# A whole encoder layer on one core: the head stage and the output mixing in one block, router logits in column strips, turnings between the halves of a tile

## The diff under test

- `mixing` has no block of its own: its instructions follow those of `heads` on each engine, with its semaphores for the loads. Only single waits stand where the boundary stood. TensorE turns the first tile's merged heads before the last unit's values; ScalarE splits four eighths of the first weight half ahead of that; the last unit's write comes after the split weights on VectorE.
- The router's weights are padded from 20 to 32 columns and become the loaded side; the turned rows move. The 8 steps go to four strips of 32 partitions, ScalarE copies the strips, and one matmul with a summing matrix adds the four strips and turns the result back. The last tile keeps the old form.
- Turnings stand between a tile's two halves, the strips behind the second half; the sum of the strips comes one tile later. The residual is added half by half.
- The stores of zeros are let go in portions of five per tile. GpSimd's counters are made before the end of attention.

```diff
+STRIP = 32
 def heads(...):
@@ block.tensor
+                def turn_first_mixed():
+                    pe.wait_ge(opened, stuck[NU])
+                    pe.wait_ge(mixw["m_normed"], 1)
+                    for half in two:
+                        for j in range(4 * half, 4 * half + 4):
+                            mm = pe.transpose(score[:, 0, P * j:P * j + P], mixw["m2"][:, P * j:P * j + P], ident[:, :])
+                        mm.then_inc(mixw["m_turned"], 1)
...
+                    if x == NU:
+                        turn_first_mixed()
                     if 0 <= x - 1 < NU:
                         values(x - 1)
-                pe.wait_ge(opened, stuck[NU])
...
+                mix["tensor"](pe)
@@ block.scalar
+                    if x == NU - 1:
+                        mix["scalar_first"](act)
                     if x:
                         move(x - 1)
...
+                mix["scalar"](act)
@@ block.vector
-                for x in range(NU + 2):
+                for x in range(NU + 1):
...
+                mix["vector"](dve, lambda: write(NU - 1))
 def mixing(...):
-                def route(n):
+        def route_strips(n):
             if n == 0:
                 pe.wait_ge(w_scaled, 1)
-                    pe.wait_ge(h_copied, 2 * n + (1 if n == NT - 1 else 2))
+            pe.wait_ge(h_copied, 2 * n + 2)
+            wait(pe, parts_copied, n)
+            for k in range(KD):
+                rows = STRIP * (k % 4)
+                mm = pe.matmul(strips[rows:rows + STRIP, 0:P], w_r[:, k, :], hT[:, k, :], start=(k < 4), stop=(k >= 4),
+                               skip_group_check=True)
+            mm.then_inc(spread, 1)
+        def route_sum(n):
+            pe.wait_ge(parts_copied, n + 1)
             wait(pe, logits_ready, n)
+            pe.matmul(lg[:, 0:NG + NE], parts[:, :], collect[:, 0:NG + NE], start=True, stop=True).then_inc(routed, 1)
-                        mm = pe.matmul(lg[:, 0:NG + NE], hT[:, k, :], w_r[:, k, :], start=(k == 0), stop=(k == KD - 1))
-                for n in range(NT - 1):
-                    mix(n, 0)
-                    mix(n, 1).then_inc(mixed, 1)
-                    if n > 0:
-                        turn_rows(n - 1)
-                    turn_merged(n + 1)
-                    if n > 0:
-                        route(n - 1)
+        mix(0, 0).then_inc(half_mixed, 1)
+        mix(0, 1).then_inc(mixed, 1)
+        turn_merged(1)
+        for n in range(1, NT - 1):
+            mix(n, 0).then_inc(half_mixed, 1)
+            if n > 1:
+                route_sum(n - 2)
+            turn_rows(n - 1)
+            turn_merged(n + 1)
+            mix(n, 1).then_inc(mixed, 1)
+            route_strips(n - 1)
...
@@ scalar
+    def scalar_first(act):
+        act.wait_ge(mixw["w_out_loaded"][0], 16)
+        split(act, 0, range(0, 3))
+        def copy_parts(n):
+            act.wait_ge(spread, n + 1)
+            wait(act, routed, n)
+            act.activation(parts[:, :], strips[:, 0:P], ACT.Copy).then_inc(parts_copied, 1)
-                act.wait_ge(m_turned, 2)
-                copy_first(0)
-                split(0, range(0, 2))
-                copy_first(1)
-                split(0, range(2, KD))
-                split(1)
+        split(act, 0, (3,))
+        copy_first(0)
+        copy_first(1)
+        act.wait_ge(*mixw["heads_summed"])
+        split(act, 0, range(4, KD))
+        act.wait_ge(mixw["w_out_loaded"][1], 16)
+        split(act, 1)
         for n in range(NT + 1):
-                    if n > 0:
-                        row_scale(n - 1)
             if n + 1 < NT:
                 scale_heads(n + 1)
+            if n > 0:
+                row_scale(n - 1)
...
@@ vector
-                lower(0, (0,))
         lower_weights(0, range(0, 2))
+        lower(0, (0,))
+        lower_weights(0, (2,))
         lower(0, (1,))
+        lower_weights(0, range(3, KD))
         lower_weights(1)
         for n in range(NT + 1):
             if n + 1 < NT:
                 norm_merged(n + 1)
+            if n == 0:
+                write_last()
+                scale_router()
+            if n > 0:
+                norm_rows(n - 1)
+            if 1 < n < NT:
+                take_logits(n - 2)
             if n < NT:
-                        residual(n)
+                residual(n, 0)
+            if n == 0:
+                residual(n, 1)
             if n + 1 < NT:
                 lower(n + 1)
+            if 0 < n < NT - 1:
+                residual(n, 1)
...
@@ gpsimd
+        pool.wait_ge(*mixw["heads_weighed"])
         pool.memset(zeros[:, :], 0.0).then_inc(zero_made, 1)
...
         for j in range(4 * LEAST_PAIRS, 4 * PAIRS):
+            pool.wait_ge(h_ready, (j - 4 * LEAST_PAIRS) // 5 + 1)
             pool.dma_start(dram["grouped"][j * ROWS:(j + 1) * ROWS, :].rearrange("p (i n) -> p i n", i=4), spread)\
                 .then_inc(zeroed, 16)
```

More of the change, by code:

```diff
@@ L965, in _ @@
                     pool.memset(bias[u][0:HD, 0:nh, SEQ + HD:TOK], NEG).then_inc(bias_ready, 1)
+                pool.wait_ge(bias_ready, sum(1 for g in range(len(pairs)) if band(g)))
+                mix["gpsimd"](pool)
             @block.tensor
@@ L1119, in move @@
                         act.activation(oT[:, U % 2, :], op[:, U % 2, 0:P], ACT.Copy).then_inc(moved, 1)
[L1121 to L1122 removed]
+                for x in range(NU):
+                    mine = [G for G in range(piece0[x], piece0[x + 1]) if not by_dve[G]]
                     while mine and mine[0] < piece0[x] + 2:
@@ new lines, in mixing, with sync, load, tensor @@
+def mixing(nc, ctx, c, a, dram, merged, h, logits, released, mixw, x_stored, wg_raw, g_ple, counts, gate_loaded):
+    sb = lambda n, s, d=F32: ctx.enter_context(nc.sbuf_tensor("mix_" + n, s, d))
+    ps = lambda n, s: ctx.enter_context(nc.psum_tensor("mix_" + n, s, F32))
+    sem = lambda n: ctx.enter_context(nc.semaphore("mix_" + n))
+    two = range(2)
+    w_out, w_low, w_r, b_r, gmo, gff, gcol = (mixw[n] for n in ("w_out", "w_low", "w_r", "b_r", "gmo", "gff", "gcol"))
+    w_high = [sb(f"w_high{i}", [P, KD, 512], F32R) for i in two]
+    xr = sb("xr", [P, 2, D])
+    xn = sb("xn", [P, 2, D])
+    rest_m2 = sb("m2", [P, D])
+    m2 = [mixw["m2"]] + [rest_m2[:, :]] * (NT - 1)
+    pair_mT = [sb(f"mT{u}", [P, KD, P], F32R) for u in two]
+    pair_low = [sb(f"mT_low{u}", [P, KD, P], F32R) for u in two]
+    mT = [mixw["mT"]] + [pair_mT[n % 2][:, :, :] for n in range(1, NT)]
+    mT_low = [mixw["mT_low"]] + [pair_low[n % 2][:, :, :] for n in range(1, NT)]
+    hT = sb("hT", [P, KD, P])
+    sq = mixw["spare"][:, 0:D]
+    sm = mixw["sm"]
+    sh = sb("sh", [P, 2])
+    parts = sb("parts", [P, P])
+    collect = sb("collect", [P, STRIP])
+    zeros = mixw["spare"][0:ROWS, D:D + D // 4]
+    tm, tx = (mixw["score"][:, i, :].rearrange("p (u n) -> p u n", u=2) for i in two)
+    om = ps("om", [P, 2, 512])
+    lg = ps("lg", [P, 512])
+    strips = ps("strips", [P, 512])
+    x_loaded = [sem(f"x_loaded{u}") for u in two]
+    act_chain, m_scale, m_normed, m_turned = (mixw[n] for n in ("act_chain", "m_scale", "m_normed", "m_turned"))
+    row_chain = sem("row_chain")
+    w_scaled = sem("w_scaled")
+    m_copied = sem("m_copied")
+    m_lowered = sem("m_lowered")
+    w_split = sem("w_split")
+    w_lowered = sem("w_lowered")
+    mixed = sem("mixed")
+    h_ready = sem("h_ready")
+    h_scale = sem("h_scale")
+    h_turned = sem("h_turned")
+    h_copied = sem("h_copied")
+    x_normed = sem("x_normed")
+    spread = sem("spread")
+    parts_copied = sem("parts_copied")
+    routed = sem("routed")
+    logits_ready = sem("logits_ready")
+    half_mixed = sem("half_mixed")
+    half_ready = sem("half_ready")
+    counts_i = {n: sb(n + "_i", [P, w], mybir.dt.int32) for n, w in COUNTS}
+    iotas = sem("iotas")
+    zero_made = sem("zero_made")
+    zeroed = sem("zeroed")
+    def sync(sp):
+        def load(n):
+            wait(sp, h_ready, n - 1)
+            sp.dma_start(xr[:, n % 2, :], a["x"][n * P:n * P + P, :]).then_inc(x_loaded[n % 2], 16)
+        sp.wait_ge(*mixw["heads_turned"])
+        load(0)
+        load(1)
+        gv = a["w_ple_gate"].rearrange("(k p) n -> p k n", p=P)
+        sp.dma_start(g_ple[:, :], a["norm_ple_cols"]).then_inc(gate_loaded, 16)
+        for n in range(NT):
+            if n + 2 < NT:
+                load(n + 2)
+            if n in (2, 4):
+                i = n // 2 - 1
+                sp.dma_start(wg_raw[i], gv[:, :, 512 * i:512 * i + 512]).then_inc(gate_loaded, 16)
+            sp.wait_ge(x_normed, n + 1)
+            sp.dma_start(dram["x_rows"][n * P:n * P + P, :], xn[:, n % 2, :]).then_inc(x_stored[n % 2], 16)
+    def tensor(pe):
+        def turn(src, dst, ready, copied, n, done):
+            pe.wait_ge(ready, n + 1)
+            for half in two:
+                wait(pe, copied, 2 * (n - 1) + half + 1)
+                for j in range(4 * half, 4 * half + 4):
```

(212 more changed lines are left out.)

271 lines of the change are left out of this document (15 added, 256 removed).

## The computation

```python
def finish_layer(h, outs, p_i, g_mix_out, w_out, norm_ffn, w_rg, b_rg, w_re, b_re, ...):
    merged = jnp.concatenate([rms_norm(og.reshape(b, t, -1)) for og in outs], axis=-1)
    merged = (merged * g_mix_out).astype(h.dtype)
    h = h + merged @ w_out
    y = hier_moe(rms_norm(h, norm_ffn).reshape(b * t, D_MODEL), w_rg, b_rg, w_re, b_re, ...)
    ...

def hier_moe(x, w_rg, b_rg, w_re, b_re, ...):
    p_group = jax.nn.softmax(xf @ w_rg.astype(jnp.float32) + b_rg, axis=-1)
    e_logits = (xf @ w_re.astype(jnp.float32) + b_re).reshape(-1, N_GROUPS, EXPERTS_PER_GROUP)
    ...
```

## The kernel as it stood

| | |
|---|---|
| median of 3 runs | 1267.24 us (1261.49 to 1269.16) |
| the profiled execution's own time | 1266.51 us |
| its span | 1264.9 us |
| TensorE matmul busy | 1209.3 us (96%) |
| TensorE weight load busy | 955.3 us (76%) |
| VectorE busy | 607.9 us (48%) |
| ScalarE busy | 503.1 us (40%) |
| GpSimd busy | 128.9 us (10%) |

### Profiler output for the unedited kernel

How to read it: one execution, slowest core, us unless ns; L and a number is a source line. 1 busy time by engine, 2 the same in 40 slices (tenths; PEclk the granted TensorE clock), 3 DMA queues, 4 the chain that set the end, 5 groups by cost and what they waited for, 6 DMA issues and landing times. The chain is left out here.

```text
span 1264.9 us, 19690 instructions
## 1 busy us (share of the span) xinstructions
PE 1209.3 (96%) x7464; PEld 955.3 (76%) x7464; DVE 607.9 (48%) x1095; ACT 503.1 (40%) x1073; POOL 128.9 (10%) x195
## 2 busy tenths in 40 slices
PE   6999999999999999988997999799999999999998
PEld 4878888888766666655666888569999999986886
DVE  4734674310145555579985333563333343344553
ACT  5713222221255556568765344433222222213221
POOL 2000000000000000000008000031111111004321
PEclk9999999999999999989998999789999999999999
DMA  8623444514186556463458982297878888755531
GB/s 295 219 67 95 144 118 133 154 59 155 39 278 214 189 199 200 120 223 125 126 214 213 259 280 94 83 306 267 278 245 269 276 258 259 251 164 170 184 117 50
DMA packets 101980, 233.65 MB, mean 185 GB/s; under 512 B 23191, under 2 KB 50850, under 8 KB 95757
## 3 DMA queue, kind: packets, MB, share of 16 engines
q1 hardware_dynamic: 79212, 166.50, 39.2%
q0 software_dynamic: 16160, 53.50, 14.5%
q10 hardware_dynamic: 6528, 12.58, 3.8%
HBM read 174.70 MB, written 59.81 MB: 185 GB/s over the span
## 5 line engine op out<-in xcount | busy, mean ns | idle before, releaser
L1868 PE MATMUL moe_gu<-moe_xT,moe_room 128*128 128x208 f32 x1024 | 188.4, 343 | 0.6 <-ACT moe_xT L1996 0.6
L438 PE MATMUL zp<-w_low,x_high 128*128 128x512 f32 x432 | 175.3, 406 | 10.9 <-DVE w_low L586 8.9
L1868 PEld LDWEIGHTS moe_gu<-moe_xT,moe_room 128*128 128x128 f32 x1024 | 182.0, 192 | 2.5 <-ACT moe_xT L1996 0.9
L438 PE MATMUL zp<-w_high,x_low 128*128 128x512 f32 x432 | 171.4, 397 | 0.0
L438 PE MATMUL zp<-w_high,x_high 128*128 128x512 f32 x432 | 171.4, 397 | 0.0
L521 ACT ACTIVATE z<-zp,ssx 128x512 f32<-128x512 f32 x54 | 37.1, 687 | 203.9 <-PE zp L438 203.9
L438 PEld LDWEIGHTS zp<-w_low,x_high 128*128 128x128 f32 x432 | 81.7, 189 | 31.5 <-DVE x_low L581 11.1
L1034 PE MATMUL heads_turn<-ident,heads_prob 128*128 128x128 f32 x596 | 90.9, 283 | 7.3 <-ACT heads_probT L1112 5.5
L1087 ACT ACTIVATE heads_prob<-heads_prob,least 128x640 f32<-128x640 f32 (+7 forms) x95 | 69.2, 728 | 70.1 <-DVE least L1161 70.1
L438 PEld LDWEIGHTS zp<-w_high,x_high 128*128 128x128 f32 x432 | 81.7, 189 | 19.8
L438 PEld LDWEIGHTS zp<-w_high,x_low 128*128 128x128 f32 x432 | 81.9, 190 | 17.8
(11 more groups left out here) (354 smaller groups left out, 2141.0 us busy)
## 6 DMA issues: line engine op xcount, KB each, us to landing
moe_room<-in_w_gu SPq DMA_DIRECT2D x16, 2048.0 KB, 10.2
moe_room<-in_w_ed POOLq DMA_DIRECT2D x16, 1024.0 KB, 11.5
scratch_grouped<-z POOLq DMA_DIRECT2D x32, 416.0 KB, 26.4
scratch_grouped<-moe_y SPq DMA_DIRECT2D x15, 832.0 KB
h<-in_w_in ACTq DMA_DIRECT2D x24, 512.0 KB, 5.0
scratch_qkT<-ring SPq DMA_DIRECT2D x36, 256.0 KB, 2.6
heads_ckT<-in_cache_kT SPq DMA_DIRECT2D x9, 1024.0 KB, 5.0
heads_cv<-in_cache_v SPq DMA_DIRECT2D x9, 1024.0 KB, 5.0
```

What stands on the lines that cost most here:

```text
L438: mm = pe.matmul(zp[:, U % 3, :], xs[:, k, n * P:n * P + P], ws[g % 2][:, k, :], start=(k == 0 and i == 0), stop=(k == KD - 1 and i == 2))
L1868: mm = pe.matmul(gu[:, u, side, BS * f:BS * f + BS], wgu[u][:, k, DE * side + P * f:DE * side + P * f + P], xT[u][:, k, :], start=(k == 0 ...
```

## On the chip

The kernel now needs 1.3% less time.

The changed kernel takes 1249.47 us (median of 4 runs, 1248.68 to 1250.85) against 1265.38 us of the kernel before (4 runs, 1261.49 to 1269.16): a ratio of 0.9871, 95% interval 0.9849 to 0.9894, 15.9 us less. The profiled executions differ by 17.8 us in their spans (1264.9 and 1247.1).

A forecast was written before the change was run, and what follows sets the result against it. TensorE was taken to bound the kernel where the change acts. Seam 5 us plus logits 8 us made 13 us, less something for unseen waits: about 12 us, so 1255 us, 1249 to 1262 in 8 of 10 cases.

The forecast's parts named there:

- The seam: Between attention and the first mixing tile: work from behind the block boundary starts in attention's last units, tile 1 about 5 us earlier.
- The first product: First product of the mixing stage, after attention: expected near 665.5 us instead of 670.22.
- The end of the half clock: First four steps of the first tile: ran at about half pace, 5.1 us against 2.8 us for four steps later.
- the wait ahead of tile 1: TensorE's wait before tile 1: grows from 1.71 to about 3.5 us, as VectorE carries extra work ahead of the lowering.
- sixteen pieces at 0.67 us: VectorE's lowered weights in the seam: 10.6 us in all, setting the pace beside 11.1 us of TensorE work.
- The logits: Router logits in mixing tiles: sixteen matmuls 0.5 us, summing 0.25 us, against 1.78 us; about 1.0 us saved on each of eight tiles.
- The price of 0.034 us an instruction: Logits in strips: pace of a matmul with 32 loaded columns, 1.08/32 us; sixteen make 0.5 us.
- moving the turnings: Steady tiles: the turnings only move, and ScalarE and VectorE have room for them; no gain counted.
- No new wait of TensorE: Steady mixing tiles: no new wait expected from the moved turnings.
- the way to 1272 us: Rival in the tiles: chained ScalarE and VectorE work stops TensorE 2 us a tile, 16 us against 13 saved; slower given 0.05.
- The portions of zeros: Stores of zeros during mixing: off the path, as no transfer was waited for in the steady tiles; no gain counted.

## Review

### Why the prediction was right, and where its terms were off

The change made the kernel 15.9 us faster (1265.38 to 1249.47 us). Forecast were 12 us off 1267.24 us, so 1255 us, with 1249 at the lower end of the range: the measured time lies 5.8 us under the forecast, 1.9 of them because the kernel before measured 1265.38 us over four runs and not 1267.24 us over three. It is only 0.5 us inside the range, so that it lies inside at all is luck in part. The main cause is twofold. Joining the two blocks takes 7.5 us off the seam between attention and the first tiles: with the boundary alone put back the seam took 38.33 us against 30.81, and the kernel 1256.43 us. Router logits in column strips take 7.0 us off the tiles: with the logits alone in the old form the eight tiles took 116.6 us against 109.6, and the kernel 1254.3 us. With both put back it took 1264.14 us. Both causes were named in the prediction, and so were their places on TensorE's path.

- **The seam was forecast at 5 us and gave 7.65.** The mechanism was right, the parts were not all. The first product was to come 4.7 us earlier; counted from attention's last prompt scores it came 5.6 us earlier (22.30 and 16.70 us). That it was forecast near 665.5 us and seen at 665.52 is luck, since attention itself came 0.9 us later in this profile. The end of the half clock was to give 2.3 us and gave 2.2. The term that was off is the wait ahead of tile 1, forecast to grow from 1.71 to 3.5 us; it was 1.82 us. VectorE was said to set the pace with sixteen pieces at 0.67 us, half of a group of two that took 1.33 us. That division was the slip: the starts of such pieces overlap the ends, one of them alone lasts 0.68 us, and eight took 4.90 us, 0.61 us each. The longer the group, the truer the pace. TensorE, at 0.70 us a step, set the pace, and VectorE finished the weights 2.3 us ahead of it. The extra work fitted into that: the last write 0.5 us, the summing matrix 0.39 us, the router's weights 0.41 us.
- **What the boundary cost has several parts.** The prediction named the waiting and the half clock. The runs part them only so far: with a boundary that waits for no load the seam was 1.9 us shorter, which is what the wait for the last loads cost; the very last was of 4 KB. The remaining 5.6 us came with a boundary that waits only for the engines: the splits and lowered weights stood behind it and ahead of the first product (TensorE idle 4.43 us), and the first steps then ran 1.28 us apart instead of 0.70. Of the 5.6 us, 4.3 passed before the first product and 1.6 in the first tile's products; the wait ahead of tile 1 was 0.25 us shorter. Putting only the first splits behind attention, with no boundary, cost 0.63 us and no clock. How the 5.6 us divide between the stop and attention's last write, which stands ahead of the boundary and behind the lowered weights without one, wasn't tried.
- **The logits were forecast at 8 us and the tiles gave 8.3.** That the two are so near is in part luck. The price of 0.034 us an instruction, read from attention's 32-column matmuls, held (0.036 us), but the strips' own share is 7.0 us, not 8. That moving the turnings would change nothing was 1.3 us off the other way: with old logits a tile takes 14.65 us where they stand between the halves, and 14.87 us where they stand before the logits. The traces put the difference in the turnings and logits themselves (3.36 us against 3.64), not in the products or a wait; why they go faster apart stays open. No new wait of TensorE came in steady tiles, as forecast, and the way to 1272 us, chains through ScalarE and VectorE that stop TensorE at each turning, didn't open: the turnings between halves follow the products without a gap.
- **A gain behind the change was missed, 2.6 us.** In both profiles of the kernel before, TensorE waited 1.37 and 1.55 us for the first gathered rows and then ran the first sixteen expert products at the lower clock level (granted 0.50 and 0.53), for 5.91 and 5.55 us. In every changed kernel they took 3.08 us at 1.00. There the low clock came earlier: the twenty products ahead of the wait took 9.8 to 10.5 us instead of 8.80 and so filled it, wholly or down to 0.90 us. The kernel with both parts put back has this form as well, so neither the strips nor the joined blocks bring it; something that all changed kernels share does, of which the order of turnings, the halved residual and the portions of zeros are the known parts. Which one, and by what path, stays open.
- **The portions of zeros** were called off the path, as no transfer was waited for in the steady tiles. For TensorE that held before and after. It didn't hold for VectorE: in the kernel before it waited 3.21 us once, at 749.4 us, for the store of normalised rows, and no more in the kernel after, where a store of zeros lands in 8.4 us instead of 26.4. TensorE's tiles were no longer for it. The effect of the portions alone wasn't measured.
- Sizes of 1 to 2 us can't be told from times here: the last scores of attention came at 646.65 and 647.92 us in two profiles of the same kernel. The shares above are read from stretches, which agree to 0.2 us in these two profiles. That is also most of why the old logits cost 7.0 us by the stretch and 4.8 us by the time: the last scores came 1.8 us earlier in that kernel.

### What to carry to other kernels

A boundary between blocks cost more here than its own wait. Of 7.5 us, 1.9 went to waiting for the last loads, the very last of 4 KB. The rest came with a boundary behind which the next stage's preparation couldn't run under the last stage's work, and part of it, 1.6 us, was the idle time paid once more at half clock. Where a matmul has few moving columns and many loaded ones, try loading the narrow side instead, with the contraction steps side by side in column strips; here this took the multiplication from 1.78 to 0.58 us, with 0.14 us for the sum. Price such a change by a matmul of the same shape elsewhere in the trace, and compare stretches between fixed points, not whole times.

### What the runs showed of the hardware that was not expected

Idle stretches of 4.43 to 8.03 us on TensorE, in the five profiles with a boundary, were followed by products at a granted clock of 0.52 to 0.60, near the lower level of 1.2 GHz; behind one of 0.85 us the clock was 1.00. With waits of 1.37 us and two more of 0.25 and 0.61 us around a few short transposes the clock fell to the lower level all the same (0.50, and 0.53 in the second profile with 1.55 us). In the six changed kernels, where the first of these waits was between nothing and 0.90 us, it stayed at 1.00. The length of that wait isn't shown to be the cause: in the kernel before the twenty products ahead of it ran at full clock, and in all six changed kernels they began at the low one (granted 0.50 to 0.58 over their first 2 us).
